# The last group of the down projection in two sweeps, with norms and x handled by halves

**Trace summary.** The page is one execution under the profiler, slowest core; times in us unless marked ns, Lnnn a source line. Parts: engine busy times, 40 slices in busy tenths (PEclk is TensorE's granted clock), DMA queues, the critical chain, the costliest instruction groups (busy, mean ns, idle before and its releaser), DMA issues.

```text
span 4260.0 us, 54643 instructions
## 1 busy us (share of the span) xinstructions
PE 3966.6 (93%) x21234; PEld 2220.5 (52%) x21264; DVE 2237.2 (53%) x4551; ACT 1084.0 (25%) x2247; POOL 69.0 (2%) x128
## 2 busy tenths in 40 slices
PE   5999998798999999999989999978889999999996
PEld 3545554567555555555545455545665555555553
DVE  3257666646354545454542576675463654445545
ACT  2146553335110000000022565534341100000001
POOL 0000000000000000000000000000000000000000
PEclk8999999899999999999999999989999999999998
DMA  5234111233221222111132121112323111112111
GB/s 217 67 120 155 48 53 37 98 108 117 92 88 71 113 91 89 40 75 40 41 110 82 52 74 52 59 63 101 125 64 114 51 40 40 40 34 81 40 35 59
DMA packets 123602, 327.94 MB, mean 77 GB/s; under 512 B 10704, under 2 KB 60560, under 8 KB 116048
## 3 DMA queue, kind: packets, MB, share of 16 engines
q1 hardware_dynamic: 103696, 261.45, 17.6%
q0 software_dynamic: 10368, 40.58, 2.5%
q10 hardware_dynamic: 9280, 22.42, 1.7%
HBM read 261.42 MB, written 54.47 MB: 74 GB/s over the span
## 4 chain that ended last, share of the span: by engine, by line
PE 79%; DVE 11%; DVEq 3%; ACT 3%; issue 2%; ACTq 1%; DMA 1%; SPq 0%; POOL 0%; POOLq 0%
PE PS L1316 36%; PE PS L814 12%; PE PS L1280 5%; PE PS L1339 4%; PE PS L799 2%; DVE big L1886 2%; DVE big L1889 2%; DVE hT L1889 2%; PE PS L1410 2%; PE PS L909 2%; PE PS L1220 2%; PE PS L747 1%; DVE big L2048 1%; PE PS L852 1%; PE PS L1240 1%
## 5 line engine op out<-in xcount | busy, mean ns | idle before, releaser
L814 PE MATMUL PS<-hT,ring 128*128 128x512 f32 (+1 forms) x2304 | 834.4, 506 | 2.4 <-ACTq L1577 2.4
L814 PEld LDWEIGHTS PS<-hT,ring 128*128 128x128 f32 x2304 | 367.9, 194 | 319.8 <-issue 304.3
L1316 PE MATMUL PS<-hT,ring 128*128 128x512 f32 x832 | 369.2, 595 | 6.1 <-issue 5.9
L1316 PE MATMUL PS<-xT 128*128 128x512 f32 x704 | 309.9, 592 | 3.4 <-DVEq L2612 2.7
L1316 PE MATMUL PS<-hT,xT 128*128 128x512 f32 x704 | 310.8, 594 | 0.0
L1316 PEld LDWEIGHTS PS<-hT,ring 128*128 128x128 f32 x832 | 157.7, 191 | 206.6 <-issue 206.0
L1611 ACT ACTIVATE big<-xT,tk 128x896 bf16<-128x896 f32 (+2 forms) x192 | 231.8, 1207 | 54.7 <-DVEq L2065 42.7
L2048 DVE TENSOR_SCALAR_CACHE_REDUCE big<-xT,tk 128x384 bf16<-128x384 f32 (+5 forms) x262 | 215.2, 821 | 26.0 <-issue 0.5
L1280 PE MATMUL PS<-big,ring 128*128 128x512 f32 x512 | 225.4, 596 | 0.0
L1316 PEld LDWEIGHTS PS<-xT 128*128 128x128 f32 x704 | 133.5, 190 | 172.8 <-issue 167.9
L1443 ACT ACTIVATE big<-big 128x1152 f32<-128x1152 f32 x72 | 83.8, 1163 | 542.7 <-DVEq L2760 529.3
(11 more groups left out here) (381 smaller groups left out, 5278.1 us busy)
## 6 DMA issues: line engine op xcount, KB each, us to landing
big<-in_w_ada SPq DMA_DIRECT2D x80, 512.0 KB, 6.1
ring<-in_w_in SPq DMA_DIRECT2D x54, 512.0 KB, 3.7
scr<-big POOLq DMA_DIRECT2D x40, 576.0 KB, 3.3
ring<-in_w_gate SPq DMA_DIRECT2D x44, 512.0 KB, 3.6
ring<-in_w_up SPq DMA_DIRECT2D x44, 512.0 KB, 4.5
ring<-in_w_out SPq DMA_DIRECT2D x32, 512.0 KB, 3.6
hT<-in_kcache SPq DMA_DIRECT2D x16, 1024.0 KB, 6.6
hT<-in_vcache SPq DMA_DIRECT2D x16, 1024.0 KB, 7.0
```

Source lines behind the costliest of these rows:

```text
L814: x = mm(PS[:, o:o + m], w[:, k, :], hT[:, k, c0:c0 + m], start=(k == 0), stop=(k == KT - 1))
L1316: i = mm(bank(b), w[:, k, :], x[:, k, :], start=(k == 0), stop=(k == n - 1))
```

**Timings so far.**

- time, median of 3 (lowest to highest): 4274.73 us (4269.58 to 4279.7)
- the profiled execution's own time, span: 4261.81 us, 4260.0 us
- busy: PE, DVE, ACT: 93%, 53%, 25%
- mean granted TensorE clock: 0.972
- chain that ended last: PE 79%, DVE 11%, DVEq 3%, ACT 3%

**Reference program.**

```python
h = rms_norm(x, norm1_g) * (1 + scale1) + shift1
u = h @ w_in
...
x = x + gate1 * (mix @ w_out)
h2 = rms_norm(x, norm2_g) * (1 + scale2) + shift2
...
y = (jax.nn.silu(ag_c + ffn_conv_b) * (h2 @ w_up)) @ w_down
x = x + gate2 * y
```

**Patch.** The last group of the down projection is made in two sweeps over its four steps. The first makes five products and the samples of every step, which completes the first token half of x and part of the second; the second makes the remaining two products of every step (4 and 6), which go only to the second token half. The weight sums that the second sweep needs are kept in buffers of their own. All norms ahead of a layer and the closing norm run by parts: first token half, samples, second token half, with two tiles squared in one instruction; the first projections of a layer and the stores of the output follow that order. At the start x is loaded by halves, and the constants `cb` later. In step 4 the samples' product comes third instead of sixth.

```diff
+SWEEP = ((0, 1, 3, "s", 5, 7), (4, 6))
...
-            def norm_sums(l, c, closing=False):
-                pe.wait_ge(*sq_added.at(l, 7 * c + 7))
-                for c0, n in CHUNKS:
-                    mm(PS[:, c0:c0 + n], ones, sqsum[:, c0:c0 + n], start=True, stop=True).then_inc(
-                        *((norm_sum.sem, 1) if closing else norm_sum.up()))
+            def norm_half(l, h, closing=False):
+                pe.wait_ge(*sq_added.at(l, 4 * h + 3))
+                mm(bank(2 - h), ones, sq_n[:, 0:512], start=True, stop=True).then_inc(*once(norm_sum, closing))
+
+            def norm_samples(l, closing=False):
+                pe.wait_ge(*sq_added.at(l, 4))
+                pe.wait_ge(*norm_rstd.at(l, 1))
+                mm(bank(2, 128), ones, sq_s[:, 0:128], start=True, stop=True).then_inc(*once(norm_sum, closing))
...
-                for n in range(3):
-                    w = use_w(R_IN + n)
-                    if n == 2:
-                        pe.wait_ge(*proj_evac.at(l, 1))
-                    project(n, w).then_inc(*proj_done.up())
+                w0 = use_w(R_IN)
+                project(0, 0, w0)
+                if l == 0:
+                    norm_samples(0)
+                w1 = use_w(R_IN + 1)
+                project(1, 0, w1, 0, 4)
+                norm_half(l, 1)
+                project(1, 0, w1, 4, KT)
+                project(0, 2, w0)
+                project(1, 2, w1)
+                project(0, 1, w0).then_inc(*proj_done.up())
+                project(1, 1, w1).then_inc(*proj_done.up())
...
+                    if d == 4:
+                        down_smp()
...
+                for d in range(D2, DN):
+                    s1, s2, s3, s4 = down_w(d)
+                    b = 4 + d % 2
+                    if d == D2 + 1:
+                        pe.wait_ge(*ff_used.at(l, down_used(DN - 1, 7)))
+                    elif d > D2 + 1:
+                        pe.wait_ge(*ff_used.at(l, down_used(d - 2, 6)))
+                    product(b, s1, d1, 3)
+                    if d == D2 + 1:
+                        norm_half(l + 1, 0, closing)
+                    product(b + 2, s4, act_block(2, 1, 1), 3)
+                    if d == D2 + 1:
+                        norm_samples(l + 1, closing)
                 pe.wait_ge(*down_added.at(l, KT))
 
-            norm_sums(NL, 0, closing=True)
+            norm_half(NL, 1, closing=True)
...
-                sc.dma_start(xT[:, 4 * q:4 * q + 4, :], a["xT"][:, 4 * q:4 * q + 4, :]).then_inc(*x_in.up())
+                sc.dma_start(xT[:, 4 * q:4 * q + 4, 0:512], a["xT"][:, 4 * q:4 * q + 4, 0:512]).then_inc(*x_in.up())
...
+                    first_root(0)
+                    modulated(0, 0, 0)
+                    modulated(0, 0, 1)
+                    sc.wait_ge(x_back.sem, 32)
+                    sample_squares()
+                    for i in range(4):
+                        squares(0, 1, i)
+                    sample_root(0)
+                second_root(l)
+                modulated(l, 0, 2)
+                modulated(l, 0, 3)
...
+                def second_sweep(d):
+                    m, b = 2 * (d - D2), 4 + d % 2
+                    dv.wait_ge(*ff_prod.at(l, down_at(d, 4)))
+                    add_tile(m + 1, 1, bank(b))
+                    add_tile(m, 1, bank(b)).then_inc(*ff_used.up())
+                    dr()
+                    dv.wait_ge(*ff_prod.at(l, down_at(d, 6)))
+                    add_tile(m, 1, bank(b + 2)).then_inc(*ff_used.up())
+                    dr().then_inc(*down_added.up())
...
+                for d in range(D2, DN):
+                    first_sweep(d)
+                    if d > D2 + 1:
+                        add_square(l + 1, 0, d - D2 - 1, closing)
+                add_square(l + 1, 0, 3, closing)
+                second_sweep(D2)
+                add_samples(l + 1, closing)
+                for i in range(2):
+                    if i == 0:
+                        dv.wait_ge(*norm_rstd.at(l + 1, 1))
+                    if closing:
+                        finished(4 * i, 4 * i + 4, 0)
+                    else:
+                        scale_quarter(i, rstd)
+                    second_sweep(D2 + 1 + i)
+                add_square(l + 1, 1, 1, closing)
+                add_square(l + 1, 1, 2, closing)
+                second_sweep(DN - 1)
...
-            for k in range(KT):
-                stt(hT[:, k, :], xT[:, k, :], final_g[:, k:k + 1], rstd, ALU.mult, ALU.mult).then_inc(*y_ready.up())
+                finished(0, KT, 1)
...
-            for k in range(0, KT, 2):
-                po.wait_ge(*y_ready.at(0, k + 2))
-                po.dma_start(a["o_y"][:, k:k + 2, :], hT[:, k:k + 2, :]).then_inc(*y_saved.up())
```

More of the change, by code:

```diff
@@ L96, in ff_at, with down_at, down_used @@
     return 8 * j + FF_ORDER[min(j, 1)].index(b) + 1
+SWEEP = ((0, 1, 3, "s", 5, 7), (4, 6))
+SWEPT = ({3: 1, 1: 2, "s": 3, 5: 4, 7: 5}, {4: 1, 6: 2})
+D2 = 8
+def down_at(d, b):
+    if d < D2:
+        return 8 * (NF + d) + ((0, 1, "s", 3, 4, 5, 6, 7) if d == 4 else (0, 1, 3, 4, "s", 5, 6, 7)).index(b) + 1
+    if b in SWEEP[1]:
+        return 8 * (NF + D2) + 6 * (DN - D2) + 2 * (d - D2) + SWEEP[1].index(b) + 1
+    return 8 * (NF + D2) + 6 * (d - D2) + SWEEP[0].index(b) + 1
+def down_used(d, b):
+    if d < D2:
+        return 8 * (NF + d) + {3: 1, 1: 2, 4: 7, "s": 4, 5: 5, 6: 6, 7: 8}[b]
+    if b in SWEEP[1]:
+        return 8 * (NF + D2) + 5 * (DN - D2) + 2 * (d - D2) + SWEPT[1][b]
+    return 8 * (NF + D2) + 5 * (d - D2) + SWEPT[0][b]
 def chunks(n):
@@ L451, in build, with down_w @@
         dws = [[hw[:, 6144 + i * 512:6144 + i * 512 + n * 128].rearrange("p (k c) -> p k c", k=n) for i in range(4)] for n in (4, 4, 3)]
+        dws[2] = [None, dws[2][1], dws[2][2], None]
+        dkept = [[big[:, 11264 + (2 * i + x) * 384:11648 + (2 * i + x) * 384].rearrange("p (k c) -> p k c", k=3)
+                  for x in range(2)] for i in range(DN - D2)]
         du, dvv = hw[:, 8192:8704], hw[:, 8704:9216]
+        def down_w(d):
+            if d < D2:
+                return dws[d // 4]
+            return [dkept[d - D2][0], dws[2][1], dws[2][2], dkept[d - D2][1]]
         HALF = (slice(0, 64), slice(64, 128))
@@ L511, in ring_freed, with once @@
                 return wout_done.at(l, out_at(0, p) if p < KT else out_at("s", p - KT))
-            return ff_prod.at(l, 8 * ((n - R_FF) // 2 + 1))
+            if n < R_DOWN:
+                return ff_prod.at(l, 8 * ((n - R_FF) // 2 + 1))
+            return ff_prod.at(l, down_at((n - R_DOWN) // 2, 7))
+        def once(signal, closing):
+            return (signal.sem, signal.unit) if closing else signal.up()
         def smp(ap):
@@ L569, in _ @@
                     load_pos(n)
+                    if l == 0 and n == 0:
+                        for q in range(2):
+                            sp.dma_start(xT[:, 4 * q:4 * q + 4, 512:TOK], a["xT"][:, 4 * q:4 * q + 4, 512:TOK]).then_inc(x_back.sem, 16)
+                    if l == 0 and n == 1:
+                        sp.dma_start(cb[:, :], a["cb"]).then_inc(*cb_in.up())
                 if l == 1:
@@ L735, in _ @@
                         load_w(R_DOWN + KT * q + m, a["w_down"][l, m, :, k0 * 128:k1 * 128], width=(k1 - k0) * 128)
+            for k in range(0, KT, 2):
+                sp.wait_ge(*y_ready.at(0, k + 2))
+                sp.dma_start(a["o_y"][:, k:k + 2, 0:512], hT[:, k:k + 2, 0:512]).then_inc(*y_saved.up())
+            sp.wait_ge(*y_ready.at(0, 2 * KT))
+            sp.dma_start(a["o_y"][:, :, TPR:TOK], hT[:, :, TPR:TOK]).then_inc(*y_saved.up())
+            for k in range(0, KT, 2):
+                sp.wait_ge(*y_ready.at(0, 2 * KT + k + 2))
+                sp.dma_start(a["o_y"][:, k:k + 2, 512:TPR], hT[:, k:k + 2, 512:TPR]).then_inc(*y_saved.up())
         @block.tensor
@@ L786, in use_w, with project @@
                     return ring[:, r % 4, :].rearrange("p (k c) -> p k c", k=8)
[L788 to L792, removed]
-                        for k in range(KT):
[L794 to L800, removed]
+                def project(n, c, w, k0=0, k1=KT):
+                    c0, m = CHUNKS[c]
+                    for k in range(k0, k1):
+                        if n == 0 and k % 4 == 0:
+                            if c < 2:
+                                pe.wait_ge(*h_ready.at(l, 2 * c + k // 4 + 1))
+                            elif k == 0:
+                                pe.wait_ge(*h_smp.at(l, 1))
+                        i = mm(pset(n % 2)[:, c0:c0 + m], w[:, k, :], hT[:, k, c0:c0 + m],
+                               start=(k == 0), stop=(k == KT - 1))
                     return i
@@ L1384, in _ @@
                         product(b, w, x)
-                for d in range(DN):
-                    g_, j = d // 4, NF + d
-                    n = 4 if g_ < 2 else 3
+                for d in range(D2):
+                    g_, j, n = d // 4, NF + d, 4
```

(190 more changed lines are left out.)

84 lines of the change are left out of this document (38 added, 46 removed).

**Estimate beforehand.** TensorE was taken to bound the kernel, waiting where the change acts for a serial chain on VectorE and ScalarE; savings of 14, 15 and 17 us make 46 us, predicting 4229 us, range 4214 to 4244.

**After the run.** The kernel now needs 0.87% less time.

The changed kernel takes 4235.10 us (median of 4 runs, 4233.06 to 4237.24) against 4272.15 us (median of 4, 4264.95 to 4279.70) for the kernel before: 37.0 us less, ratio 0.9913 with a 95% interval of 0.9894 to 0.9932. The prediction was 4229 us, 4214 to 4244.

What follows compares the result with a forecast made beforehand.

Steps and rivals of the forecast that it cites:

- The boundary: Layer boundary, 17.6 us gap: eight second-sweep products cover the first half's norm, 3 to 4 us stay exposed; about 14 us saved.
- 2 us that the low clock costs behind the gap: Layer boundary: the sums' six instructions and first projections run at about half rate, some 2 us more after the gap.
- The start: Before projecting starts at 67.6 us: three half additions and two scalings halve the chain, weights land earlier; about 17 us saved.
- The end: Program end: the second sweep hides the first half's norm and store, leaving about 6 us scalings; about 15 us saved.
- The store: Program end: last store, issued at 4246.7 and ending near 4260, was to leave some 5 us for the second half.
- The samples' new place in step 4: Samples' product in step 4: its new place touches no wait that the profile shows; neutral.
- The strongest way to slower: Second sweep and a layer's projections: short waits keep the clock low, 20.6 and 49 us doubled, near 4298 us; slower 0.02.

**Why the prediction held, point by point.**

**The main cause.** The change takes most of three serial chains of VectorE and ScalarE off TensorE's way: at the start (18.3 us less up to the end of the first three projections), at the layer boundary (12.8 us) and at the end (11.5 us). The kernel went from 4272.15 to 4235.10 us. With the start's order alone put back it took 4251.74 us, with the second sweep alone put back 4255.38, with both 4272.53, against 4234.94 for the changed kernel and 4274.66 for the kernel before in the same series. So the two parts add up (16.8 and 20.4 us alone, 37.6 together) and account for nearly all of the gain of 39.7 us in that series.

**The boundary, forecast at 14 us saved.** The reasoning was that eight products, 20.6 us, lie over the first half's norm, and that only the evacuation of the last products stays exposed, 3 to 4 us. It measured 3.2 us where 17.6 had been, and 12.8 us net: 14.4 us of gap, less 1.1 us for norm sums that now sit between products, and less 0.5 us by which the three projections grew (49.0 to 49.6 us) with the second half's sums among them. The forecast had also counted on 2 us that the low clock costs behind the gap. Of these 0.3 came back (48.7 us of projections without the sums): the 3.2 us of waiting are followed by the low clock too, and over the first 12 us of projecting the granted clock was 0.86, after 0.81 before the change. (The forecast priced an instruction at 0.43 us by a row that gives 2.74 us for six, 0.46 each. The price was right all the same: 24 instructions of the second sweep took 10.47 us.) The 3.2 us that remain are not the norm: the first half's input was ready 1.7 us before the last product ended. The first projection stands behind a wait for all additions, though by the kernel's text it writes bank 0 of PSUM, TensorE's output memory, and the second sweep's products lie in banks 4 to 7. Whether it could start earlier was not tried. With the sweep undone and the norms still by halves TensorE waits 4.4, 1.6 and 4.5 us again, and the stretch is 9.7 us longer: at the boundary the sweep carries three quarters of the gain and the halving the rest.

**The start, forecast at 17 us saved.** Right in size. Loading x by whole rows again, with all else changed, moved the first projection from 47.8 to 53.5 us. So of the 19.5 us by which it came earlier in the changed kernel, some 5.6 are the earlier weights, and the remaining 14 the shorter chain: additions from 10.2 to 4.8 us and scalings from 10.0 to 4.5, as forecast, and the norm's sums, which the forecast left out here, from 4.2 to 2.1. The two do not simply add: with the start's order put back, weights that landed 4.7 us earlier left the first projection at 67.4 us, after 67.6 before the change. One reason was wrong: the weights were said to land earlier because less of x is ahead of them. With all of x issued ahead, but loaded by column halves, they landed at 16.3 us, against 21.0 by whole rows and 15.2 in the changed kernel. Of the 5.8 us only about 1 is the lesser amount; the rest is the shorter rows. The Trainium skill, "DMA: Bandwidth & Descriptors", section "Queues, rings and completion order", says that a DMA engine takes turns between the queues packet by packet. The traces agree: between 6 and 10 us the two queues moved 95 and 96 packets with x by whole rows, 289 and 290 with x by halves, and so 1.46 MB of x against 0.29 MB of the weights' queue in the one case and 0.58 against 1.03 MB in the other.

**The end, forecast at 15 us saved.** This term was too large: 11.5 us. Its scalings were right, 10.7 to 5.4 us, and the way from the last product to them fell from 14.5 to 10.5, less 1.1 us for norm sums between products. The store was mis-sized. It was to fall from some 13 us behind the scalings to 5, 8 us saved; the program ended 10.4 us behind them (4224.7 to 4235.1), after 13.6 us before (4246.4 to 4260.0), 3.2 us saved. The view of the DMA queues shows why: the last bytes moved 2.6 us behind the scalings instead of 5.2, which is the halving that was forecast, but the program ends 7.8 us after that (4227.3 to 4235.1), and 8.4 before (4251.6 to 4260.0). In that tail no queue moves a byte, and it hardly shrank with the store; the forecast had counted it as store. What it holds no run shows.

**In all, forecast at 46 us saved.** The medians give 37.0 us in the first series and 39.7 (4274.66 to 4234.94) in the one with 13 runs of the kernel before; the three places give 42.6 (1.3 more than forecast at the start, 1.2 less at the boundary, 3.5 less at the end). So the saving was forecast 6 to 9 us too high, and the time lay in the range because that reached 15 us to either side. Of what the medians lack against the three places, a piece of 4.6 us is found where the change does nothing, at the start of the down projection. TensorE waits 3.14 us there in either kernel. Its timeline in the second layer, of the kernel before:

```profile
3924.10 7.13 PE L1316 MATMUL PS<-hT 128*128 128x512 f32 x16 [3.14 <-DVEq L2653]
```

And of the changed kernel:

```profile
3907.85 10.00 PE L1379 MATMUL PS<-hT 128*128 128x512 f32 x16 [3.14 <-DVEq L2805]
```

The same 16 instructions take 2.9 us more behind the same wait, and in the first layer 8.83 instead of 7.13 us, 1.7 more: the granted clock fell there for a while from 2.4 to 1.2 GHz in the changed kernel (0.91 over the 20 us from 3910) and not in the profile of before (1.00 over the 20 us from 3926.25, the same place). It is no chance of one execution: in all six profiles taken with the change or parts of it these 16 instructions take 8.5 to 10.0 us, in both layers. The kernel with both parts put back is one of them (10.0 and 8.8 us), though it is as slow as the kernel before. Why the clock falls in these and not in the one profile of before is not settled. Whether the rest of the second layer is lengthened by the change at all is not settled either: the stretch is 1907 to 1911 us in all six profiles, and 1894.6 in the single profile of before, which is an execution 12.9 us faster than that kernel's median. The kernel with both parts put back has 1907.0 us there at a median like that of the kernel before, which speaks for a fast profile of before rather than for a cost of the change. The sum of the places and the medians leave room for some 3 to 6 us (42.6 against 39.7 and 37.0).

**The samples' new place in step 4, forecast as neutral.** They moved from fifth place to third (the section on the change says sixth). It was not tried alone. In the chain TensorE's pieces follow each other without a gap around step 4 in both kernels, and what is left of the change with both large parts undone, this move among it, is worth 2.1 us in the medians, where the 95% interval (0.9986 to 1.0004 of the kernel before) includes no difference.

**The strongest way to slower**, new short waits that hold the clock at its low level through the sweep and the projections of a layer, did not happen. In the second sweep the granted clock was 1.00, and over the three projections 0.97, against 0.95 before.

**What to carry to other kernels.**

Where a reduction over a finished result stands between two stages of TensorE, order the last stage's products so that one half of the result is complete early, and make the products that only the other half needs last; both parts are needed, since halving without the reordering gave a quarter of the gain at the boundary (3.1 to 3.9 of 12.8 us) and little at the end (1.1 to 1.7 of 11.5). Count what a tail holds besides the transfer before halving it: here 8 us of 13.6. And where two queues race for the DMA engines at the start, look at the length of their packets: cutting a bulk load into shorter rows brought the other queue's weights 4.7 us forward with the same bytes issued ahead of them. That is worth something only if the weights are what the chain waits for.

**What was not expected of the hardware.**

The clock's falls depend on more than the length of the wait in front of them. Behind the same wait of 3.14 us TensorE kept its full clock in the profile of the kernel before, in both layers (7.13 us for 16 instructions), and lost it in the changed kernel's (10.00 and 8.83 us), where TensorE's instructions are the same. And small differences of the mean clock are worth much over a long stretch: in the second layer's 1,900 us TensorE was busy for 1,797.6 us in the profile of before and for 1,812.7 us in the changed kernel's, at mean granted clocks that read 0.98 and 0.97; the kernel with both parts put back had 1,809.5 us at what also reads 0.98. So before spans are compared, the places that a change touches have to be cut out of the two traces.
